# Reordering the third transposes, the value tiles and a VectorE sum in a pipelined attention stage

**Profile.** One profiled execution on the slowest core, in us unless ns is written; L12 is line 12 of the kernel. 1 busy time (PEld: TensorE's weight loads), 2 busy tenths in 40 slices (PEclk: granted clock), 3 DMA queues, 4 the chain that ended last, 5 costly groups with the idle time before them and its releaser, 6 DMA issues.

```text
span 2664.0 us, 36760 instructions
## 1 busy us (share of the span) xinstructions
PE 2603.6 (98%) x14360; PEld 2162.8 (81%) x14360; DVE 1560.5 (59%) x2453; ACT 762.7 (29%) x1293; POOL 619.8 (23%) x600
## 2 busy tenths in 40 slices
PE   6999999999999999999999999999999999999998
PEld 5888888888888877877777779988778888888887
DVE  5545554454544446247675579977448666666665
ACT  3100000000000024233345568872123222222224
POOL 1064466565440000003440027560000000000001
PEclk8999999999999999999999999999999999999999
DMA  6322112222221103112224310005401111111122
GB/s 238 110 68 68 63 52 84 91 78 93 82 68 41 39 19 120 52 60 61 72 73 125 100 48 1 2 17 179 137 16 48 47 63 55 55 47 47 47 63 87
DMA packets 198294, 187.75 MB, mean 70 GB/s; under 512 B 7645, under 2 KB 149770, under 8 KB 198026
## 3 DMA queue, kind: packets, MB, share of 16 engines
q1 hardware_dynamic: 190160, 171.83, 20.3%
q10 hardware_dynamic: 7994, 13.97, 1.4%
HBM read 161.39 MB, written 24.38 MB: 70 GB/s over the span
## 4 chain that ended last, share of the span: by engine, by line
PE 91%; DVE 4%; ACT 2%; DMA 1%; issue 1%; ACTq 0%; POOL 0%; SPq 0%; DVEq 0%; POOLq 0%
PE psum L222 21%; PE psum L223 21%; PE psum L224 21%; PE psum L1120 5%; PE psum L1122 5%; PE psum L1123 5%; PE psum L2441 3%; PE psum L2461 1%; PE psum L2460 1%; PE psum L2415 1%; PE psum L2416 1%; PE psum L2051 1%; PE psum L544 0%; DVE wh L197 0%; DVE wl L199 0%
## 5 line engine op out<-in xcount | busy, mean ns | idle before, releaser
L222 PE MATMUL psum<-nh,wh 128*128 128x512 f32 (+2 forms) x1688 | 629.9, 373 | 6.0 <-DVE nl L595 4.9
L223 PE MATMUL psum<-nl,wh 128*128 128x512 f32 (+2 forms) x1688 | 615.3, 365 | 0.0
L224 PE MATMUL psum<-nh,wl 128*128 128x512 f32 (+2 forms) x1688 | 614.2, 364 | 0.0
L222 PEld LDWEIGHTS psum<-nh,wh 128*128 128x128 f32 (+1 forms) x1688 | 318.0, 188 | 71.5 <-issue 10.7
L223 PEld LDWEIGHTS psum<-nl,wh 128*128 128x128 f32 (+1 forms) x1688 | 318.0, 188 | 52.7 <-issue 4.1
L224 PEld LDWEIGHTS psum<-nh,wl 128*128 128x128 f32 (+1 forms) x1688 | 317.7, 188 | 52.8
L222 PE MATMUL psum<-hidh,wh 128*128 128x512 f32 (+1 forms) x880 | 328.7, 374 | 3.5 <-DVE h L925 3.0
L223 PE MATMUL psum<-hidl,wh 128*128 128x512 f32 (+1 forms) x880 | 324.9, 369 | 0.0
L224 PE MATMUL psum<-hidh,wl 128*128 128x512 f32 (+1 forms) x880 | 323.9, 368 | 0.0
L197 DVE CAST wh<-raw 128x1024 fp32r<-128x1024 f32 (+1 forms) x111 | 84.7, 763 | 322.5 <-PE psum L224 322.4
L892 ACT ACTIVATE silu_a<-psum 128x512 f32<-128x512 f32 (+1 forms) x66 | 34.7, 527 | 827.1 <-PE psum L224 827.1
(11 more groups left out here) (351 smaller groups left out, 4750.9 us busy)
## 6 DMA issues: line engine op xcount, KB each, us to landing
raw<-in_w_ffn_up_dram SPq DMA_DIRECT2D x88, 512.0 KB, 3.9
mod_part<-in_w_mod_dram SPq DMA_DIRECT2D x96, 256.0 KB, 4.2
raw<-in_w_ffn_down_dram SPq DMA_DIRECT2D x44, 512.0 KB, 3.5
raw<-in_w_in_dram SPq DMA_DIRECT2D x34, 512.0 KB, 3.9
mod_raw<-in_w_mod_dram SPq DMA_DIRECT2D x12, 1024.0 KB, 10.8
gates_saved<-staged ACTq DMA_DIRECT2D x40, 256.0 KB, 2.0
merge_gate<-gates_saved SPq DMA_DIRECT2D x8, 1024.0 KB, 5.2
x_rows<-in_x_dram SPq DMA_DIRECT2D x8, 512.0 KB, 8.3
```

The source lines that it names most:

```text
L222: pe.matmul(o, hi_w, hi_x, start=first, stop=False)
L223: pe.matmul(o, hi_w, lo_x, start=False, stop=False)
L224: return pe.matmul(o, lo_w, hi_x, start=False, stop=last)
```

**Old kernel.**

| what | value |
|---|---|
| time before, median of 3 | 2665.78 us (2664.36 to 2667.89) |
| the profiled execution's own time | 2665.78 us |
| its span in the profile | 2664.0 us |
| busy: PE, DVE, ACT, POOL | 98%, 59%, 29%, 23% |
| chain of waits, share on PE | 91% |
| chain of waits, share of PE at L2441 (transposes) | 3% |
| chain of waits, share of PE at L2460 and L2461 (values), each | 1% |
| chain of waits, share of PE at L2415 and L2416 (scores), each | 1% |

**Task.**

```python
def one_block(qi):                       # 128 queries of one head
    s = jnp.einsum('bkgqd,bksd->bkgqs', qi, kt).astype(jnp.float32) * scale
    p = jax.nn.softmax(s, axis=-1).astype(vt.dtype)
    return jnp.einsum('bkgqs,bksd->bkgqd', p, vt)
```

**Change tried.** In TensorE's loop, each step from 4 on now first transposes the third group of block i-2, then does its first value tiles, then the context scores of step i+1, and then the first and second group of block i-1 with nothing between them. In even steps the value tiles were split 4 and 2 between the step's start and its end; they are split 3 and 3. In odd steps the order is as it was. In VectorE's loop, `finish` moves from ahead of the reciprocal (`inverse`) and the first `low` to a place between the first and the second `low`.

```diff
--- before.py
+++ after.py
@@ -2470,25 +2470,18 @@
         for i in range(N_STEP + 4):
             if i == 1:
                 turn(0, (0, 1))
-            v, even = (i - 4) // 2, i % 2 == 0
-            if i >= 4 and even:
-                values(v, range(0, 4))
             if 2 <= i < N_STEP + 2:
                 turn(i - 2, (2,))
-            if i >= 4 and not even:
-                values(v, range(6, K_TILES))
-            if i + 1 < N_STEP and not (even and i >= 2):
+            if i >= 4:
+                values((i - 4) // 2, range(6, K_TILES) if i % 2 else range(0, 3))
+            if i + 1 < N_STEP:
                 score(i + 1, True)
             if 2 <= i <= N_STEP:
-                turn(i - 1, (0,))
-            if i + 1 < N_STEP and even and i >= 2:
-                score(i + 1, True)
-            if 2 <= i <= N_STEP:
-                turn(i - 1, (1,))
+                turn(i - 1, (0, 1))
             if i + 2 < N_STEP:
                 score(i + 2, False)
-            if i >= 4 and even:
-                values(v, range(4, 6))
+            if i >= 4 and i % 2 == 0:
+                values((i - 4) // 2, range(3, 6))
             if i in EARLY_MERGE:
                 merge_early_pe(pe, merge_p0, EARLY_MERGE.index(i))
 
@@ -2598,12 +2591,12 @@
             if i < N_STEP:
                 context_maximum(dve, i)
                 bias(dve, i)
-            if i >= 6 and i % 2 == 0:
-                finish((i - 6) // 2)
             if i <= N_STEP:
                 inverse(i - 1)
             if 2 <= i < N_STEP + 2:
                 low(i - 2, 0)
+            if i >= 6 and i % 2 == 0:
+                finish((i - 6) // 2)
             if 2 <= i < N_STEP + 2:
                 low(i - 2, 1)
             if i + 1 < N_STEP:
```

**After the run.** Change in run time: +0.51%.

The changed kernel takes 2679.5 us (median of 5, 2674.9 to 2680.95) beside 2664.36 us for the kernel before in the same comparison (2661.04 to 2667.89). The ratio, over all 21 runs of the changed kernel (median 2677.9 us), is 1.0051 with a 95% interval of 1.0041 to 1.0062: 13.6 us slower (10.9 to 16.5, the ratio times 2664.36).

The account below looks back on a forecast made before the run. TensorE, with no idle time, was taken to bound attention, so added waits lengthen it: 0.3 us plus 0.2 us, 0.5 us in some 30 of 32 pairs, makes 15 us; forecast 2681 us, range 2671 to 2690.

Parts of the forecast that it names:

- `finish` behind the first low: VectorE, even steps: `finish` (0.42 us) now follows the first low, so values behind the reciprocals' transposes wait another 0.2 us.
- The sum: Attention's pairs of query blocks: both TensorE waits together 0.5 us, in some 30 of the 32 pairs, 15 us.
- the first wait: TensorE, head of an even step: the third group stands about 0.3 us for VectorE's first low.
- later readers had room: Second low and latent maximum come about 0.4 us later, but their readers seem to have that much room.
- The way to the other side: TensorE gains 0.1 us a pair, 3 us in all, ending at 2663 us; chance of faster 0.07.
- The part by way of ScalarE: Within the faster case: ScalarE gets its copies early enough that TensorE gains; no separate size given.

**Why the prediction was right, and where its parts were off.**

**The main cause: the third group of transposes (`turn(i - 2, (2,))`, two key tiles), now at the head of an even step, waits for VectorE's first low (`low(i - 2, 0)`), which empties its PSUM bank.** The prediction said that TensorE would stand there, because that low ends a chain which TensorE itself starts, so that no engine can run ahead of it: the pair's last value product, ScalarE's two copies of the sum and the reciprocals (`fold`), its copy of the first four transposed tiles (`high`), and VectorE's subtraction for them (`low`). The runs bear it out: with that move alone the kernel took 2675.2 us beside 2663.03 us, a ratio of 1.0045 [1.0029, 1.0062], beside 1.0051 [1.0041, 1.0062] for the whole change, and the trace shows the wait in every pair. In the trace of the changed kernel the chain is 0.38 us and 0.29 us of ScalarE for the fold's two copies, 0.61 us for the first high copy, 0.70 us for the low on VectorE and 0.14 us until the transposes start. From the start of the last value product to the transposes that makes 2.59 us, while TensorE has 2.14 us of its own work in between. Before, four value tiles stood ahead of these transposes as well, and that was enough to cover the chain.

**Its size.** The prediction had 0.3 us a pair for this wait. It measured 0.45 us: with the move alone the transposes start 0.68 us after the last score does, where the reciprocals started 0.23 us after it before. The idle time that the profile prints there, 0.28 us, is less, as it counts from the modelled end of the last score. The prediction had put the start of the transposes at the end of the low; they start 0.14 us after it. It had also taken half of a row of two lows, 0.64 us, for the first one, which takes 0.70 us. The pair period grew by less, 0.36 us (7.59 us with the move alone, 7.23 us before), since the move also gives something back: from the reciprocals to the pair's last value product TensorE took 5.08 us before and takes 4.74 us, so that the two transposes cost 0.34 us among the value tiles and 0.25 us at the head of the step. Why they cost less there is not shown.

**`finish` behind the first low.** The prediction gave 0.2 us a pair to the reciprocals' wait for it; it measured 0.08 us, the difference of 7.67 us and 7.59 us with `finish` put back. This term was mis-sized because it holds in half of the pairs. In 12 pairs of 23 the reciprocals start 0.41 us after the third group, whose two transposes take 0.25 us: a gap of 0.16 us, near the forecast. In the other 11 they start 0.28 us after it, a gap of 0.03 us, because `finish` there begins 0.08 us before the first low has ended, instead of 0.03 us after. That the move is cheap here does not make it cheap: alone in the kernel before it took 2687.14 us, ratio 1.0091, because the reciprocals then open the even step and wait out the chain and `finish` as well.

**The sum.** 0.5 us in 30 pairs, 15 us, was forecast; a pair grew by 0.44 us (7.67 beside 7.23 us). That these are so close is in part luck: the first wait was 0.15 us longer than its term, the second 0.1 us shorter, and the 0.1 us that the move gives back stood in no term of the sum. In the profile the first 29 distances from pair to pair grow by 0.37 to 0.53 us, 12.9 us together, and the last two shrink by 1.0 us, so that the loop of 32 pairs grew by 11.9 us (228.2 to 240.1 us from the first to the last reciprocals). The time grew by 13.6 us (10.9 to 16.5).

**What the prediction did not see.** It held that later readers had room, and looked at the second low and the latent maximum only. Behind the first wait stands a second, which the other moves on TensorE make: in an even step the context scores now come after three value tiles and two transposes instead of four tiles and six transposes, and come to the end of the exponential too early (0.34 us of idle time in their weight loads). In the whole change this wait does not show, since the first has already held TensorE back. It shows when the first is taken away: with the third group put behind the three value tiles and `finish` in its old place, the kernel still took 2672.02 us, ratio 1.0040 [1.0026, 1.0055], with a pair period of 7.48 us. With the context scores put back too, it took 2660.93 us beside 2660.91 us. So either wait alone makes the kernel slower, the first by 0.36 us a pair and the second by 0.25 us, and they do not add, because time spent in the first is time that the second need not wait for. Taking the first away alone brought little of the time back.

**The way to the other side** was that small gaps would close, ScalarE would get its copies earlier, and TensorE would gain 0.1 us a pair. A gain of that size is there, the 0.1 us by which the third group costs less at the head of the step, but the wait that comes with it is larger. The part by way of ScalarE did not count: its idle time before its third copies (6.7 us in 1600 to 1780 us before) does vanish from its waits, but ScalarE then waits 24.6 us in that stretch for the eight transposes, which come later, and in the pair whose chain of waits is shown neither lies on that chain.

The Trainium skill, "Perfetto Trace Analysis", section "Optimization Strategy", advises to find the gaps on the engine one optimizes, and the semaphore and the instruction behind each. The trace here agrees as far as the first gap goes (0.28 us, ended by the low); the second, 0.34 us, could be found only in a run without the first.

The Trainium skill, "PSUM — Partial Sum Buffer", section "PSUM bank collisions raise a hardware error", asks that engines be kept apart by bank and group of 32 partitions, not by address. By that rule the reciprocals (columns 256 to 511 of bank 7) have to wait for `finish`, which reads columns 0 to 255 of the same 64 partitions of it. No run here went without that wait.

**What to carry to other kernels.**

In a pipeline where one engine is never idle, ask of every instruction that moves forward in its queue what it waits for, and follow that back until it meets the same engine: where a chain that begins and ends on it is longer than the work it has in between, the difference is paid each round (here 2.59 us against 2.14 us). What stood ahead of the instruction was its cover, so count the work that a reorder takes away ahead of each wait, not only the work that it moves. After a reorder has lost time, undoing the wait that the trace shows may bring another to light; price each move alone before crediting the whole loss to one.

**What the runs showed that was not expected.**

The hand-over between engines is a term of its own: 0.14 us from the end of a VectorE subtraction that reads a PSUM bank to the transposes on TensorE that reuse it. And a move that costs 24 us alone (`finish`, 2687.14 us beside 2663.03 us) cost 2.3 us inside the whole change (the loops are 240.1 us and 237.8 us without it).

In these traces a VectorE instruction began before the one ahead of it had ended, or not, by where its result went. `finish` reads partitions 0 to 63. For heads 0, 2, 4 and 6, where it writes partitions 0 to 63, it began 0.08 us before the end of the low ahead of it; for the other heads, where it writes partitions 64 to 127, it began 0.03 us after that end. So the gap at the reciprocals comes and goes in runs of four pairs, one head each.
